# Which column holds the fifth expert's fixed block in the routed layers

### What is the reference?

```python
def hier_moe(h, w_grp, b_grp, w_exp, b_exp, w_gate, w_up, w_down):
    ...
    pg = jax.nn.softmax((t @ w_grp).astype(jnp.float32) + b_grp, axis=-1)
    p_top, grp = lax.top_k(pg, 1)
    le = jnp.einsum('td,gde->tge', t, w_exp).astype(jnp.float32) + b_exp
    le_sel = le[jnp.arange(T), grp[:, 0]]
    val, idx = lax.top_k(le_sel, MOE_TOP_K)
    wts = jax.nn.softmax(val, axis=-1) * p_top
    eid = grp * MOE_EXPERTS_PER_GROUP + idx
    combine = jnp.sum(jax.nn.one_hot(eid, MOE_EXPERTS, dtype=jnp.float32) * wts[..., None], axis=1)
    ...
        a = jax.nn.silu(jnp.einsum('td,edh->teh', t, w_gate[sl])) * jnp.einsum('td,edh->teh', t, w_up[sl])
        a = a * combine[:, sl, None].astype(a.dtype)
        y = y + jnp.einsum('teh,ehd->td', a, w_down[sl]).astype(t.dtype)
```

### Which lines change?

The fifth expert's block moves from column 3 to column 0 of group 1. The places of all the other blocks are numbered anew: column 0 now holds places 0 to 9 (groups 2 to 11), column 1 places 10 to 20, column 2 21 to 31 and column 3 32 to 42 (groups 1 to 11). Before, columns 0, 1 and 2 held 0 to 10, 11 to 21 and 22 to 32, and column 3 held 33 to 42 in groups 2 to 11. The weights fetched a round early for group 2 are those of column 0 instead of column 3.

```diff
 def place(g, j):
-    if (g, j) == (1, 3):
+    if (g, j) == (1, 0):
         return E1_PLACES - 1
-    return E1_LATER * j + g - 1 - (j == 3)
+    return E1_LATER * j + g - 2
...
-    lane = lane - BLK * (i // BLK == 3)
+    lane = lane - BLK
     held = np.where(g[None, :] == 0, fixed[:, None], lane[:, None] + BLK * (g[None, :] - 1))
-    held[96:128, 1] = BLK * (E1_AWAY + 4) + np.arange(BLK)
+    held[0:32, 1] = BLK * (E1_AWAY + 4) + np.arange(BLK)
...
                 for g in range(1, E1_GROUPS):
-                    at = [block_at(g, j) for j in range(3)]
-                    at.append(block_at(*{1: (2, 3), 2: (1, 3)}.get(g, (g, 3))))
+                    at = [block_at(*{1: (2, 0), 2: (1, 0)}.get(g, (g, 0)))]
+                    at += [block_at(g, j) for j in range(1, 4)]
                     for s in range(12):
                         routed(g, s, *at[s % 4])
...
                         if g == 1:
                             pe.wait_ge(S("early_in"), 128 * (m + 1))
-                            w[3] = early_weights(a)
+                            w[0] = early_weights(a)
...
                     if g == 1:
-                        w[3] = early_down
+                        w[0] = early_down
...
-                link(V.memset(rt_new[:, 0:E1_PLACES:E1_LATER], 1.0))
+                V.memset(rt_new[:, 0:1], 1.0)
+                link(V.memset(rt_new[:, E1_LATER - 1:E1_PLACES:E1_LATER], 1.0))
```

### Where does the old version spend its time?

One profiled execution on the slowest core, in us unless ns is written; L12 is line 12 of the kernel. 1 busy time (PEld: TensorE's weight loads), 2 busy tenths in 40 slices (PEclk: granted clock), 3 DMA queues, 4 the chain that ended last, 5 costly groups with the idle time before them and its releaser, 6 DMA issues.

```text
span 2110.4 us, 31667 instructions
## 1 busy us (share of the span) xinstructions
PE 1701.8 (81%) x13313; PEld 1055.3 (50%) x13313; DVE 440.7 (21%) x1093; ACT 416.3 (20%) x993; POOL 0.6 (0%) x5
## 2 busy tenths in 40 slices
PE   6999997999999987999996575665999975665556
PEld 5868664567676544686662131211677541322113
DVE  3343310124633110235300010000253200100002
ACT  3042321113623211323210000000243210000001
POOL 0000000000000000000000000000000000000000
PEclk9999999999999999999997787877999987888878
DMA  9878999797639998935599999999926799999997
GB/s 358 279 265 331 387 373 416 294 314 261 221 136 395 382 407 364 293 120 191 219 412 419 420 421 422 421 421 420 344 91 249 287 418 422 420 422 421 421 421 296
DMA packets 189364, 716.21 MB, mean 339 GB/s; under 512 B 28796, under 2 KB 97832, under 8 KB 121000
## 3 DMA queue, kind: packets, MB, share of 16 engines
q1 hardware_dynamic: 188508, 713.66, 86.4%
q10 hardware_dynamic: 716, 0.53, 0.1%
HBM read 832.63 MB, written 1.05 MB: 395 GB/s over the span
## 4 chain that ended last, share of the span: by engine, by line
PE 52%; DMA 35%; DVE 5%; ACT 3%; SPq 3%; issue 2%; ACTq 0%; DVEq 0%
DMA ring<-in_w 28%; PE ps L1083 20%; PE ps L1582 6%; PE ps L1489 6%; DMA ring<-in_moe_w_up 5%; PE ps L1633 3%; PE ps L1499 3%; PE ps L1060 2%; PE ps L1520 2%; SPq L873 1%; PE ps L1228 1%; PE ps L1444 1%; DMA ring<-in_ada_w 1%; DMA ring<-in_moe_w_down 1%; PE ps L1149 1%
## 5 line engine op out<-in xcount | busy, mean ns | idle before, releaser
L1582 PE MATMUL ps<-ring,ptb 128*32 128x512 f32 x1904 | 298.5, 780 | 193.3 <-DMA ring<-in_w 180.9
L1582 PEld LDWEIGHTS ps<-ring,ptb 128*32 128x32 f32 x1904 | 78.5, 138 | 399.7 <-issue 385.4
L1489 PE MATMUL ps<-ring,hT 128*32 128x256 f32 x3008 | 185.1, 398 | 45.2 <-DMA ring<-in_moe_w_up 15.9
L1633 PE MATMUL ps<-ring,pb 128*32 128x512 f32 x1024 | 154.1, 751 | 73.7 <-DMA ring<-in_w 72.4
L1489 PEld LDWEIGHTS ps<-ring,hT 128*32 128x32 f32 x3008 | 109.7, 114 | 125.6 <-issue 62.6
L1083 PE MATMUL ps<-xT,ring 128*128 128x256 f32 (+2 forms) x640 | 139.4, 386 | 0.8 <-ACT xT L1933 0.5
L1633 PEld LDWEIGHTS ps<-ring,pb 128*32 128x32 f32 x1024 | 40.6, 133 | 178.9 <-issue 173.6
L1083 PEld LDWEIGHTS ps<-xT,ring 128*128 128x128 f32 (+2 forms) x640 | 114.9, 186 | 26.0 <-issue 8.4
L1083 PE MATMUL ps<-hT,ring 128*128 128x256 f32 x544 | 120.8, 385 | 1.5 <-ACT hT L1935 1.5
L2783 DVE TENSOR_TENSOR kT<-pb,ps 128x1024 f32<-128x1024 f32 x8 | 9.8, 1222 | 505.5 <-ACT pb L2152 505.5
L1083 PEld LDWEIGHTS ps<-hT,ring 128*128 128x128 f32 x544 | 104.5, 193 | 16.9 <-issue 1.9
(11 more groups left out here) (520 smaller groups left out, 1938.7 us busy)
## 6 DMA issues: line engine op xcount, KB each, us to landing
ring<-in_w SPq DMA_DIRECT2D x358, 1024.0 KB
ring<-in_moe_w_gate SPq DMA_DIRECT2D x96, 1024.0 KB
ring<-in_moe_w_up SPq DMA_DIRECT2D x96, 1024.0 KB
ring<-in_moe_w_down SPq DMA_DIRECT2D x96, 1024.0 KB
ring<-in_ada_w SPq DMA_DIRECT2D x48, 1024.0 KB
ring<-in_diff_w_in SPq DMA_DIRECT2D x12, 1024.0 KB
ring<-in_w_o SPq DMA_DIRECT2D x8, 1024.0 KB
ring<-in_ple_gate_w SPq DMA_DIRECT2D x8, 1024.0 KB
```

What stands on the lines that cost most here:

```text
L1489: last = mmul(ps[32 * j:32 * j + 32, a, 0:ff], xblk[g % 2][:, k, 32 * j:32 * j + 32], w[j][k], start=(k == 0), stop=(k == C - 1))
L1582: last = mmul(ps[32 * j:32 * j + 32, 2 * a + h, :], xg[:, k, 32 * j:32 * j + 32], w[j][2 * k2 + h], start=(k == 0), stop=(k == C - 1))
L1633: last = mmul(ps[32 * j:32 * j + 32, 6 + h, :], hidT2[:, c, 32 * j:32 * j + 32], w[j][2 * c2 + h], start=(c == 0), stop=(c == C - 1))
```

### How long did it take before?

| | |
|---|---|
| time, median of 3 runs | 2115.47 us (2107.22 to 2118.52) |
| profiled execution: time, span | 2112.28 us, 2110.4 us |
| PE busy | 1701.8 us (81% of the span) |
| matmuls of the experts' gate and up (L1489) | 185.1 us busy, 45.2 us idle just before them |
| matmuls of the experts' down (L1520) | 87.4 us busy, 9.1 us idle before |
| chain that ended last: loads of up weights, of down weights | 5%, 1% of the span |
| granted TensorE clock, mean | 0.913 of full speed |

### Faster or slower?

The edit hardly moved the run time (+0.44%).

The changed kernel takes 2124.62 us (median of 5 runs, 2121.92 to 2125.71), the kernel before 2115.47 us: 1.0044 times as long, 95% interval 1.0029 to 1.0059. It is slower by 9 us, inside the predicted range and, by the median, inside 0.5%, though the interval reaches past that; the forecast had been 5 us. The profiled execution took 2124.62 us with a span of 2122.8 us, 12.4 us more than the span before, so the profiled pair stands a little further apart than the medians.

What follows compares the result with a forecast made beforehand. Each routed group was bounded by the longer of its new blocks' loads and TensorE's own work; about 4 us more in the first layer and 1 us in the second made 5 us slower, 2120 us, range 2109 to 2131.

Steps and rivals of the forecast that it cites:

- the sum of 5 us: Whole kernel: about 4 us more in the first routed layer and about 1 us more in the second, giving 2120 us.
- The reading of the issue times: Routed layers: a group's four down loads issue in near 0.85, 1.15 or 1.5 us, meaning one, two or three blocks loaded.
- The first layer's sequence: Blocks loaded by groups 1 to 11 of the first routed layer after the change: 3,2,2,3,2,3,3,3,2,1,1.
- That lighter rounds early on would be worth nothing: Groups 0 to 3, about 19 us or more on TensorE: lighter rounds merely idle the queue, no gain.
- The first layer's term: First routed layer: a three-block round now falls on group 8, about 4 us more, after a few won back at group 6.
- The few us that the prediction saw won back at group 6: First routed layer, group 6: a few us gained before group 8's three-block round costs about 4 us more.
- The second layer's term: Second routed layer: the last heavy round moves from group 9 to group 10, its 18.42 us wait with it: about 1 us more.
- The rate itself, 423 GB/s in the full stretch: Queue in routed layers: a block's three weights of 1 MiB cost 7.4 us; two blocks fit under a group, three take 22 us.
- The strongest way to a faster time: New column tops save more repeats than they add, or smaller backlog: about 2106 us; faster by over 0.5% had chance 0.08.

### Why was the prediction right in its mechanism and short in its size?

The main cause is the order of the loads. The renumbering gives group g+1 the loads that group g had, so rounds of three blocks (a round is the loads of one group) leave the long early groups, under which they were hidden, and fall under short ones, which wait for them. With the fifth expert left in its old column and only the new order of loads, the kernel took 2122.63 us, 1.0042 times the kernel before (1.0028 to 1.0055), nearly the whole change (2124.62 us, 1.0044). With the fifth expert in the new column and the old order it took 2117.17 us (1.0016, 1.0002 to 1.0029). With all routed loads left out, the kernels with the old and the new placement took 2061.43 and 2060.15 us. The terms that follow are read from the profiled pair, whose two layers stand 11.3 us apart, a little more than the 9 us of the medians. That the time stayed inside the range of 2109 to 2131 us is owed to the width of the range: the sum of 5 us was about half of what came.

The reading of the issue times was right. The prediction took SyncE's issue time for a group's four down weights (0.85, 1.15 or 1.5 us) as a count of one, two or three blocks loaded. The bytes that vanish without the loads, 157.30 MB, are the 50 blocks that it counted in the kernel before. The first layer's sequence came out as forecast. In the second, group 2 loaded one block where two had been forecast: a repeat was saved there. It was worth nothing, since group 2's matmuls do not wait for weights in either kernel.

That lighter rounds early on would be worth nothing was nearly right. Groups 1 to 3 of the second layer gather tokens and take 19.1 us each without any load, which covers two blocks at 7.4 us each. After the change the second layer's queue was busy for 0.77 of the stretch with the gathers instead of 0.94, which gained 1.0 us, and the 5.2 MB that came later cost 6.5 us.

The first layer's term had the right place and was somewhat small: 4 us forecast, 5.7 measured in the profiled pair. Its heavy rounds went from groups 5, 6 and 7 to 6, 7 and 8. The first of them had been covered by group 4, which has router rows as well, small matmuls for the routers of the second block (24.6 us from one group's scatter matmuls to the next group's, in both kernels). Now all three are under groups of 14.9 us: the interval that ends behind group 8's up matmuls went from 17.7 to 22.0 us. It lies between these scatters (start us, us, then the instruction), before:

```profile
373.03 3.72 PE L1499 MATMUL ps<-pn,qT 128*128 128x256 f32 x16
390.71 3.72 PE L1499 MATMUL ps<-pn,qT 128*128 128x256 f32 x16
```

and after:

```profile
371.65 3.72 PE L1499 MATMUL ps<-pn,qT 128*128 128x256 f32 x16
393.67 3.72 PE L1499 MATMUL ps<-pn,qT 128*128 128x256 f32 x16
```

The few us that the prediction saw won back at group 6 came to 0.3 us there and 0.6 us at group 5, since group 6's round still had three blocks.

The second layer's term failed: "about 1 us more", measured 5.5. The prediction let only the last heavy round's wait move with its round, and took the 18.42 us that the chain followed that round's down load for the wait. TensorE stood still for 1.38 us of them, in the kernel before (the idle time in brackets):

```profile
832.39 3.64 PE L1520 MATMUL ps<-ring,kT 128*32 128x512 f32 x32 [1.38 <-DMA ring<-in_moe_w_down]
```

In fact the whole run of six rounds (3,2,3,2,3,3 blocks) moved. It is bound by the queue: 16 blocks at 7.4 us are 118 us, and its six intervals took 119.76 us before and 121.95 after, with the DMA engines busy throughout. The two stretches (start and end, length, busy TensorE, weight loads, VectorE, ScalarE and GpSimd, granted clock, DMA share, GB/s), the kernel before first:

```profile
707.31:827.07 119.76, 95.69 (x1104) 58.94 (x1101) 11.58 (x24) 23.53 (x54) 0.00 (x0) 0.97 1.01 415
731.77:853.72 121.95, 98.47 (x1073) 57.48 (x1069) 11.58 (x24) 18.93 (x42) 0.00 (x0) 0.90 1.00 413
```

Before, it began under group 3, whose own work is 19.1 us, so that 19.1 us of it were hidden; after, it began under group 4, whose own work is 14.9 us, and group 3's 19.1 us are spent beside it. That is 4.2 us which the sum left out, and the six rounds themselves were 2.2 us longer; 0.9 us came back at the end, where an interval of 15.8 us, with the wait of 1.38 us in it, became 14.9. The three make the 5.5 us.

The reason that the idle queue cannot use its time is the ring: a group's weights go into the slots that the group before it frees. SyncE issued group 5's gate weights of the second layer at 729.69 us, when group 4's gate matmuls were done, and its up weights at 732.47 us; TensorE's timeline shows when they were used (the wait before it in brackets):

```profile
740.20 3.66 PE L1489 MATMUL ps<-ring,hT 128*32 128x256 f32 x64 [0.32 <-DMA ring<-in_moe_w_gate]
748.68 5.92 PE L1489 MATMUL ps<-ring,hT 128*32 128x256 f32 x64 [4.82 <-DMA ring<-in_moe_w_up]
```

19 us pass from the first issue to the up matmuls, and nothing of it could be fetched in the early groups, while the queue was idle.

The rate itself, 423 GB/s in the full stretch, was the right price of a block. The Trainium skill, "Perfetto Trace Analysis", section "Roofline", has a core that is alone active bounded by its 16 DMA engines at about 435 GB/s in all. The 421 to 423 GB/s of these traces stay under that bound and come near it.

The strongest way to a faster time, repeats saved at the new tops of the columns, did not come: the count of blocks stayed at 25 in each layer.

What stays open: the fifth expert in the new column with the old order of loads was still about 3 us slower than the kernel before, with later landings and matmuls at a lower clock in group 1 of the second layer and group 5 of the first. The changed kernel's group 1 shows no such loss (27.3 and 26.1 us from group 0's first matmul to its scatter, 27.7 and 26.3 before), so a cost of the column was neither found in the changed kernel nor excluded.

How much of the loss is TensorE's lower clock was not isolated either. In the changed kernel's profile the gate and up matmuls were busy 6.5 us longer and waited 0.7 us less than before; with the new order of loads and the old column they were busy 2.7 us longer and waited 5.3 us more. Where the queue is busy throughout, slower matmuls can only take the place of waiting; that is an argument, and no run held the clock fixed. One place stands outside it: the last of the six heavy rounds ends with group 10's up matmuls at a granted clock of 0.68, in 5.28 us instead of 3.59, and no wait for weights follows. So about 1.7 of the second layer's 5.5 us can be the clock's, and by that argument not much more.

### What carries over to other kernels?

Where a ring lets loads run only one group ahead, count the blocks of each round against what its own group takes: a light round under a long group is lost queue time, and a heavy round under a short group is a wait, even if the bytes are the same. Put the loads that can't be hidden elsewhere under the longest compute, and judge a placement by the length of the run of rounds that the queue bounds and by what compute stands beside it, not by the wait of its last round. A count of what was loaded can be had from issue times, and be confirmed by the bytes.

### What did the runs show of the hardware?

A wait for weights can cost twice. A run of 64 gate or up matmuls takes 3.6 us at a granted clock of 1.00, which is 2.4 GHz. After waits the clock was lower in the changed kernel's second layer, as these stretches show (start and end, length, busy time of the engines, granted clock, DMA share, GB/s): the up runs of groups 5, 9 and 10, which followed waits of 4.82, 3.81 and 3.78 us for weights.

```profile
748.68:754.53 5.85, 5.85 (x65) 2.97 (x65) 0.00 (x0) 0.00 (x0) 0.00 (x0) 0.60 1.02 426
826.10:832.48 6.38, 6.38 (x64) 3.33 (x64) 0.00 (x0) 0.00 (x0) 0.00 (x0) 0.55 1.01 416
848.44:853.72 5.28, 5.28 (x65) 3.27 (x65) 0.00 (x0) 0.00 (x0) 0.00 (x0) 0.68 1.01 422
```

With 2.4 and 1.2 GHz as the two levels, a mean of 0.55 to 0.68 is a stretch that ran mostly at the lower one. It does not follow each such wait: in the kernel before, one of 3.82 us was followed by a run at full clock, one of 3.78 us by a run at 0.68. And it comes without such a wait too: group 2's up matmuls in the first layer, right behind the small matmuls of the router rows, ran at 0.70. The three, in this order:

```profile
801.12:804.71 3.59, 3.59 (x65) 2.35 (x65) 0.00 (x0) 0.00 (x0) 0.00 (x0) 1.00 0.99 415
761.48:766.75 5.27, 5.27 (x64) 3.23 (x64) 0.00 (x0) 0.00 (x0) 0.00 (x0) 0.68 1.01 420
263.57:268.67 5.10, 5.10 (x66) 2.42 (x65) 0.00 (x0) 0.00 (x0) 0.00 (x0) 0.70 0.99 413
```

The Trainium skill, "TensorE: Matmul & The Clock Gate", section "HAM oscillation — how this bites in real kernels", tells of a kernel whose waits for DMA dropped the clock again and again, so that the next burst began at the lower clock; the first three stretches agree, the run at full clock behind a wait of 3.82 us does not. Over the second layer's stretch TensorE was busy 168.39 us before and 174.87 us after with the same matmuls, at a mean clock of 0.98 and 0.94.
